# A transformer layer on Trainium2: the final norm's factor copies moved into the sample's down projection, and the prompt's silu placed behind the next block's first tap

**Profile.** The page is one execution under the profiler, slowest core; times in us unless marked ns, Lnnn a source line. Parts: engine busy times, 40 slices in busy tenths (PEclk is TensorE's granted clock), DMA queues, the critical chain, the costliest instruction groups (busy, mean ns, idle before and its releaser), DMA issues.

```text
span 729.2 us, 9484 instructions; the slowest of 8 cores (721.4 to 729.2 us)
## 1 busy us (share of the span) xinstructions
PE 605.3 (83%) x3047; PEld 275.2 (38%) x3100; DVE 471.1 (65%) x547; ACT 408.7 (56%) x507; POOL 149.5 (21%) x181
## 2 busy tenths in 40 slices
PE   0346696986359889899977999999999999999993
PEld 0122242463214334344433444446444444344441
DVE  1256979799596558969979988830234356789214
ACT  1447688977842578756595544723123467666311
POOL 2001000100100101222233210211001028875202
PEclk9769997998569999999999999999999999999997
DMA  8996812690994613973333344999438464999902
GB/s 183 227 220 170 140 23 37 90 171 1 212 204 162 116 29 59 154 136 58 59 59 58 58 84 69 203 170 169 87 58 149 83 116 87 222 211 170 177 2 115
DMA packets 23334, 87.45 MB, mean 120 GB/s; under 512 B 2805, under 2 KB 3061, under 8 KB 22264
## 3 DMA queue, kind: packets, MB, share of 16 engines
q0 software_dynamic: 18720, 63.58, 52.7%
q1 hardware_dynamic: 4568, 23.27, 9.3%
HBM read 144.11 MB, written 6.30 MB: 206 GB/s over the span
## 4 chain that ended last, share of the span: by engine, by line
PE 50%; DVE 17%; ACT 12%; issue 10%; DMA 10%; DVEq 1%; POOL 0%; ACTq 0%; POOLq 0%; SPq 0%
PE psum_all L751 14%; PE psum_all L800 11%; DMA sb_wring<-wada 8%; PE psum_all L896 5%; DVE ft_p L1661 3%; PE psum_all L882 3%; PE psum_all L684 2%; PE psum_all L738 2%; PE psum_all L561 2%; DVE ft_p L1664 2%; PE psum_all L859 2%; PE psum_all L546 2%; DVE ft L1600 2%; DMA x<-xs 2%; PE psum_all L509 2%
## 5 line engine op out<-in xcount | busy, mean ns | idle before, releaser
L751 PE MATMUL psum_all<-h,sb_wring 128*128 128x512 bf16 x753 | 172.2, 382 | 11.5 <-DVE ft L1603 6.4
L751 PEld LDWEIGHTS psum_all<-h,sb_wring 128*128 128x128 bf16 x768 | 74.7, 98 | 105.0 <-issue 20.5
L1211 ACT ACTIVATE ft<-psum_all,sb_pp 128x1024 f32<-128x1024 f32 x48 | 57.3, 1198 | 46.3 <-PE psum_all L751 46.3
L1600 DVE SCALAR_TENSOR_TENSOR ft<-psum_all,sb_pp,ft 128x1008 f32<-128x1008 f32 x48 | 60.6, 1262 | 24.4 <-ACT ft L1211 24.2
L1603 DVE SCALAR_TENSOR_TENSOR ft<-psum_all,sb_pp,ft 128x1008 f32<-128x1008 f32 x48 | 60.8, 1268 | 5.0
L800 PE MATMUL psum_all<-hid,sb_wring 128*128 128x512 bf16 x261 | 60.0, 385 | 1.0 <-DVE hid L1590 0.9
L467 PE MATMUL psum_all<-sb_csil,sb_wring 128*128 128x2 bf16 x384 | 11.9, 164 | 44.7 <-DMA sb_wring<-wada 33.5
L1661 DVE SCALAR_TENSOR_TENSOR ft_p<-psum_all,sb_pp,ft_p 128x510 f32<-128x510 f32 x48 | 35.7, 744 | 16.5 <-ACT ft_p L1272 16.5
L358 POOL DMA_DIRECT2D sb_wring<-wup x36 | 20.0, 556 | 122.9 <-PE psum_all L684 44.4
L882 PE MATMUL psum_all<-h_p,sb_wring 128*128 128x512 bf16 x188 | 42.2, 379 | 1.6 <-DVE ft_p L1664 1.4
L882 PE MATMUL psum_all<-h_p,wring 128*128 128x512 bf16 x188 | 42.0, 379 | 1.4 <-DVE ft_p L1664 1.2
(11 more groups left out here) (195 smaller groups left out, 1049.4 us busy)
## 6 DMA issues: line engine op xcount, KB each, us to landing
sb_wring<-wup POOLq DMA_DIRECT2D x36, 512.0 KB, 6.6
sb_wring<-wada POOLq DMA_DIRECT2D x24, 512.0 KB, 12.6
x<-xs SPq DMA_DIRECT2D x4, 2048.0 KB, 18.0
sb_wring<-wdn POOLq DMA_DIRECT2D x20, 384.0 KB, 8.6
sb_wring<-win POOLq DMA_DIRECT2D x13, 512.0 KB, 10.0
wring<-wup POOLq DMA_DIRECT2D x12, 512.0 KB, 7.8
wring<-wdn POOLq DMA_DIRECT2D x12, 384.0 KB, 12.0
xres<-xs SPq DMA_DIRECT2D x4, 1024.0 KB, 19.1
```

Of the source, the lines that this page charges most:

```text
L751: ins = pe.matmul(ps[:, b + t, :], lhsT=wcol(s, k, h), rhs=h2[:, k, cols(t)], start=k == 0, stop=k == 7)
L1211: act.activation(out=ft[:, o, h, :], in_=wide(b), func=AF.Identity, bias=pp[:, pcols("fb", fc)], scale=pp[:, pcols("fw", 48 + fc)]).then_i ...
L1600: dve.scalar_tensor_tensor(out=sv[:, :, 1:64], in0=pv[:, :, 0:63], scalar=pp[:, pcols("fw", fc)], in1=sv[:, :, 1:64], op0=ALU.mult, op1=AL ...
```

**Starting point.**

| what | value |
|---|---|
| time, median of three runs | 730.25 us (729.32 to 730.42) |
| profiled execution, slowest core | 729.2 us (cores 721.4 to 729.2) |
| TensorE (PE) busy | 605.3 us, 83% |
| VectorE (DVE) busy | 471.1 us, 65% |
| ScalarE (ACT) busy | 408.7 us, 56% |
| GpSimd (POOL) busy | 149.5 us, 21% |
| prompt's up projection, PE L882 | 384 weight loads, first at 584.8 us, last at 671.7 us |
| its side taps, DVE L1661 and L1664 | 48 + 48, 35.7 + 35.9 us, 744 and 749 ns each |
| its middle taps, ACT L1272 | 48, 34.5 us, 764 ns each |
| its silu, ACT L1275 | 24, 15.1 us, 630 ns each; 24.8 us idle before them |
| gain copies of the sample, ACT L1278 | 8, 9.1 us, 1133 ns each |
| its products, POOL L421 | 24, 30.4 us, 1267 ns each |
| granted TensorE clock in 576 to 706 us | 1.00 (2.4 GHz) |

**Reference program.**

```python
def conv_ffn(h, p, grid):
    z = h @ p["ffn_up"]                       # 1024 -> 2 x 3072
    bsz, n, f2 = z.shape
    if grid:                                  # the sample: rows of 64
        rows = n // GRID_W
        z = dw_conv(z.reshape(bsz, rows, GRID_W, f2), p["ffn_conv_w"], p["ffn_conv_b"],
                    FFN_CONV_LEFT).reshape(bsz, n, f2)
    else:                                     # the prompt: the whole sequence
        z = dw_conv(z, p["ffn_conv_w"], p["ffn_conv_b"], FFN_CONV_LEFT)
    g, val = jnp.split(z, 2, axis=-1)
    return (jax.nn.silu(g) * val) @ p["ffn_down"]

# in layer():   x = x + g2 * conv_ffn(h, p, grid)
def rms_norm(x, gain):
    xf = x.astype(jnp.float32)
    y = xf * lax.rsqrt(jnp.mean(xf * xf, axis=-1, keepdims=True) + EPS)
    return (y * gain.astype(jnp.float32)).astype(x.dtype)
# at the end:   y_prompt = rms_norm(xp, final_norm); y_sample = rms_norm(xs, final_norm)
```

**Change tried.** The copy of each finished tile of the sample with the final norm's gain is issued right behind that tile's square, during the sample's down projection, and no longer in eight blocks of the prompt's up projection. In the prompt's up projection ScalarE's silu of block j is issued behind the first middle tap of block j + 1 and ahead of its second; the last block's silu follows the loop. No other engine's program changes.

```diff
--- before.py
+++ after.py
@@ -1221,6 +1221,8 @@
             if m >= 3:
                 act.wait_ge(*p_norm.at(("f", m - 3)))
             act.activation(out=sqf[:, m % 3, :], in_=xres[:, m, :], func=AF.Square).then_inc(*a_sq.up(("f", m)))
+            act.activation(out=xres[:, m, :], in_=xres[:, m, :], func=AF.Copy, scale=pp[:, pcols("fnorm", m)]).then_inc(
+                *a_fin.up(m))
 
         def pgelu(name, sg, m, dst):
             act.wait_ge(*sg.at(("p", m)))
@@ -1261,6 +1263,9 @@
                            bias=modT[:, 24 + k, 1:2]).then_inc(*a_h2.up(("p", k)))
         sq_f(7)
 
+        def psilu(j):
+            act.wait_ge(*v_tap.at(("p", j, 0, 1)))
+            act.activation(out=ft_p[:, j % 3, 0, :], in_=ft_p[:, j % 3, 0, :], func=AF.Silu).then_inc(*a_silu.up(("p", j)))
 
         for j in range(NUP):
             o = j % 3
@@ -1271,14 +1276,11 @@
                 act.wait_ge(*p_up.at(("p", j, h)))
                 act.activation(out=ft_p[:, o, h, :], in_=ps[:, b, :], func=AF.Identity, bias=pp[:, pcols("fb", fc)],
                                scale=pp[:, pcols("fw", 48 + fc)]).then_inc(*a_tap.up(("p", j, h)))
-            act.wait_ge(*v_tap.at(("p", j, 0, 1)))
-            act.activation(out=ft_p[:, o, 0, :], in_=ft_p[:, o, 0, :], func=AF.Silu).then_inc(*a_silu.up(("p", j)))
-            if j in FINAL:
-                k = FINAL.index(j)
-                act.activation(out=xres[:, k, :], in_=xres[:, k, :], func=AF.Copy, scale=pp[:, pcols("fnorm", k)]).then_inc(
-                    *a_fin.up(k))
+                if h == 0 and j:
+                    psilu(j - 1)
             if j == 1:
                 rstd(("f",), ("f", 7), wide(6), float(D), rsf[:])
+        psilu(NUP - 1)
 
         act.activation(out=tmpl[:, 0:1], in_=pp[:, pcols("one")], func=AF.Ln).then_inc(*a_set.up("ln"))
         for k in range(8):
```

**Outcome.** Change in run time: -0.68%.

The changed kernel took 725.08 us (median of four runs, 723.86 to 726.03) against 730.03 us for the kernel before (median of four, 729.32 to 730.42): a ratio of 0.9932, 95% interval 0.9914 to 0.9949. That is 4.95 us less, where 3.9 us less was forecast; the time lies 0.2 us under the stated range. In five of the runs behind the times of this document (two of the kernel before, three of the experiments' kernels) the cores of one die showed a lower granted clock and the time was 751 to 804 us; all times and ratios given are of the other runs.

What follows compares the result with a forecast made beforehand. TensorE was meant to bound the prompt's up projection but was held back by ScalarE's in-order taps, silu and copies. Removing waits of 2.6 + 0.8 + 0.5 = 3.9 us gave 730.25 - 3.9 = 726.3 us, range 725.3 to 728.2.

Steps and rivals of the forecast that it cites:

- The waits for VectorE's taps and GpSimd's last product all go: Prompt's up projection and first down projection: all three TensorE waits vanish, as VectorE keeps its 3.0 us a block.
- 2.6 + 0.8 + 0.5 = 3.9 us: TensorE's waits removed: 2.6 us in seven up-projection waits, 0.8 and 0.5 us at the first down projection.
- The copies in the sample's down projection cost nothing: ScalarE largely idle there; normed input at about 583.5 us, before TensorE's need at 585.2; nothing added to the sum.
- A later silu holds up GpSimd's products and with them the buffers: Rival in prompt's up projection: old waits stay, two copies reach TensorE (2 x 1.13 us), 732.5 us; chance of slower 0.03.

**Why the direction and the mechanism were right and the size was not.**

**Main cause.** The kernel became faster because a loop between ScalarE and VectorE in the prompt's up projection was broken: VectorE's taps of a block's first half, then the silu, then in eight of 24 blocks a gain copy of 1.13 us, then the next block's first tap, all in ScalarE's program order. Two blocks with a copy and one without took 11.36 us in this loop against 10.35 us of matmuls, and TensorE had to wait for banks. With the change the two last stages of TensorE, the prompt's up and down projections, last 124.5 instead of 130.0 us on all eight cores: 5.5 us, the measured outcome. The time of the slowest core fell by 4.95 us, from 730.03 to 725.08 us, with an interval of 3.7 to 6.3 us (ratio 0.9914 to 0.9949), which holds those 5.5 us.

**"The waits for VectorE's taps and GpSimd's last product all go": right.** No gap between two matmuls longer than the regular 0.216 us is left in the two stages.

**"2.6 + 0.8 + 0.5 = 3.9 us", the term for what the waits are worth: the step that failed.** These are the idle times that the view of waits shows, and they were taken for the time lost. A matmul of 512 columns is shown with 379 ns, but in a stream one begins every 216 ns; the idle is counted from the end of the last one, and the stream would have gone on 163 ns before that end. Around one wait the last matmul began at 609.49 us and the next at 610.39 us: 0.68 us lost, 0.52 us shown. Over the two stages of one core the starts of the matmuls give 5.55 us lost: 3.84 us shown, 9 x 0.163 = 1.47 us of overlap, and 0.24 us in two gaps too short to be shown. Put right, the sum is 730.25 - 5.5 = 724.75 us, against 725.08 us measured. The timing alone would not have told 3.9 from 5.5 us, as its interval holds both; the traces do. The Trainium skill, "TensorE: Matmul & The Clock Gate", section "Step-by-step: what each phase is for", says that the drain of a matmul overlaps the next one's fill, so that an isolated one costs more than one in a stream, 216 ns at 512 columns. The trace agrees with its 216 ns between starts.

The loss could have been read without any of this from the stage as a whole: the up projection lasted 87.9 us from its first weight load to the next stage's, while its 384 matmuls and the two of a norm laid between them take 386 x 0.216 = 83.4 us. In the same way the 192 loads of the down projection spread over 42.2 us, where 191 x 0.216 = 41.3 us would do.

**"The copies in the sample's down projection cost nothing": right.** The stretch from the prompt's value projection to its up projection lasted 81.8 us on six cores before and on seven after; the others took 83.3 to 83.5 us, and on them the granted clock in this stretch was 0.98 instead of 1.00. The copy ahead of the prompt's second rstd brought the normed input from 2.9 to 1.7 us ahead of TensorE's start, and the last copy delayed the first tap by about 1 us without a wait of TensorE.

**The two parts were credited together; each alone is enough.** The prediction took the copies out and the reordering as one mechanism. With the copies alone moved the up projection lasted 83.4 us and the kernel took 722.85 us (0.9918 of before, 0.9886 to 0.9950). With the silu alone moved it was 83.3 us and 721.87 us (0.9911, 0.9883 to 0.9939). The intervals of these and of the whole change overlap, and the stages agree to 0.1 us, so no time ranks the three; the 0.1 us is one gap between matmuls that only the kernel with the silu in its old place keeps. The gains do not add, because both cut the same loop: without copies its turn is 3.09 us, under TensorE's 3.45; with the next tap ahead of the silu, what VectorE needs next no longer stands behind the silu and the copy.

**It was the order, not the amount of work, that made the copies cost.** A second pass of about 1.05 us put beside each of the eight copies cost TensorE 7.3 us with the silu in its old place (736.39 us, ratio 1.0094) and nothing with the silu behind the next first tap (124.5 us for both stages, 722.95 us, ratio 0.9925).

**"A later silu holds up GpSimd's products and with them the buffers" (the way to the other side): real, but harmless.** In the changed kernel five first taps of ScalarE wait 7.3 us in sum for GpSimd's products to free a buffer, and GpSimd is shown busy for 9.5 to 9.9 of 10 us there. TensorE has no gap in the stage all the same. That GpSimd is the next engine to bind here is a reading of these rows; no run put more work on it.

**Not settled.** The time from the last matmul's weight load to the end spreads over 14.3 to 15.7 us on the cores before and 14.5 to 16.2 us after; what makes a core one of the longer ones was not looked into. Of the difference between 5.5 us in the traces and 4.95 us in the times no cause was isolated; it is inside the interval. Nor was it looked into why TensorE's clock falls in the sample's down projection on some cores and not on others; three of 16 did so in the two traces, 1.6 us each.

**What to carry to other kernels.**

Where an engine with spare time still holds TensorE up, look for a loop in program order: an instruction that waits for another engine, standing ahead of the one which that engine needs next. Break it once, by order or by taking the load out; here the second cure of the same loop brought nothing more than 0.1 us. Price TensorE's waits by the starts of its matmuls, or by the stage's length against matmuls times their spacing, not by the idle shown: each wait costs one overlap more (here 0.163 us), and many short waits add up to a term of the sum.

**What was not expected of the hardware.**

- A gap between matmul starts of 0.307 or 0.367 us appears in no wait of the view, since it is shorter than the 0.379 us that a matmul is shown with; two of them cost 0.24 us.
- ScalarE's passes one behind the other begin 0.09 us before the last one's shown end, so a pass of 1.04 us adds 0.95 us. Their shown durations, added up, overstate what ScalarE needs: tap, silu, tap, copy and a second square sum to 4.34 us by their shown times and took 3.83 us.
